# A four-layer hybrid decoder trunk on eight cores: a fourth weight buffer, the convolution taps moved ahead of the gelu and the gate product, a pair of output-projection tiles moved inside the first down tile, and the output stored in quarters

**Profile.** The page is one execution under the profiler, slowest core; times in us unless marked ns, Lnnn a source line. Parts: engine busy times, 40 slices in busy tenths (PEclk is TensorE's granted clock), DMA queues, the critical chain, the costliest instruction groups (busy, mean ns, idle before and its releaser), DMA issues.

```text
span 3300.3 us, 52193 instructions; the slowest of 8 cores (3246.4 to 3300.3 us)
## 1 busy us (share of the span) xinstructions
PE 2965.1 (90%) x16972; PEld 1343.9 (41%) x17280; DVE 2044.1 (62%) x3498; ACT 1653.3 (50%) x2441; POOL 665.9 (20%) x1184
## 2 busy tenths in 40 slices
PE   5589998989999898998989999998999988998987
PEld 2234444444444344444444444444444443443433
DVE  7557384676747557377664738467674755746553
ACT  6556264554636446365554626455463644635432
POOL 2112121131211212122121212113121121211210
PEclk8689999999999999999999999999999999999999
DMA  7568998978889898988889899887988987888686
GB/s 149 127 113 155 156 174 144 163 140 167 167 157 162 151 175 152 165 163 150 153 149 181 150 164 176 151 160 141 166 163 159 160 148 147 152 149 148 123 146 133
DMA packets 186869, 507.34 MB, mean 154 GB/s; under 512 B 52528, under 2 KB 57712, under 8 KB 179824
## 3 DMA queue, kind: packets, MB, share of 16 engines
q0 software_dynamic: 131312, 387.21, 72.7%
q1 hardware_dynamic: 55296, 116.78, 11.1%
HBM read 837.59 MB, written 53.48 MB: 270 GB/s over the span
## 4 chain that ended last, share of the span: by engine, by line
PE 65%; DMA 12%; DVE 8%; ACT 8%; issue 6%; SPq 1%; DVEq 0%; ACTq 0%; POOL 0%; POOLq 0%
PE ps L311 64%; DMA ring<-w_down 4%; DMA ring<-w_up 3%; DVE fcv L920 2%; ACT L641 2%; ACT fcv L629 2%; DMA u<-us 1%; DMA mring<-w_in 1%; ACT L644 1%; DMA us<-uT 1%; DMA out<-XB 1%; ACT grs L629 1%; DVE interm L912 1%; ACT rstd L629 1%; SPq L1435 1%
## 5 line engine op out<-in xcount | busy, mean ns | idle before, releaser
L311 PE MATMUL ps<-Af,ring 128*128 128x512 bf16 x5445 | 1280.9, 387 | 110.7 <-DMA ring<-w_up 36.2
L311 PEld LDWEIGHTS ps<-Af,ring 128*128 128x128 bf16 x5632 | 542.8, 99 | 781.7 <-issue 190.5
L311 PE MATMUL ps<-Am,mring 128*128 128x512 bf16 x2765 | 668.2, 393 | 69.0 <-DVE Am L912 52.8
L311 PE MATMUL ps<-interm,ring 128*128 128x512 bf16 x2767 | 630.9, 382 | 34.0 <-DMA ring<-w_down 30.7
L920 DVE SCALAR_TENSOR_TENSOR fcv<-ps,pp,fcv 128x511 f32<-128x511 f32 x704 | 523.9, 744 | 106.5 <-ACT cyb L854 103.4
L912 DVE TENSOR_TENSOR XB<-XB,ps 128x1024 f32<-128x1024 f32 (+1 forms) x192 | 165.7, 865 | 604.7 <-PE ps L311 504.2
L629 ACT ACTIVATE SQ<-XB 128x512 bf16<-128x512 f32 (+1 forms) x200 | 147.8, 762 | 717.7 <-DVE XB L912 651.0
L1335 POOL DMA_DIRECT2D ring<-w_up x352 | 188.8, 536 | 1362.7 <-PE ps L311 1312.3
L311 PEld LDWEIGHTS ps<-Am,mring 128*128 128x128 bf16 x2816 | 279.3, 100 | 432.1 <-issue 139.8
L311 PEld LDWEIGHTS ps<-interm,ring 128*128 128x128 bf16 x2816 | 276.4, 99 | 372.7 <-issue 50.5
L629 ACT ACTIVATE fcv<-fcv 128x512 f32<-128x512 f32 x355 | 224.7, 633 | 315.0 <-DVE fcv L920 312.5
(11 more groups left out here) (206 smaller groups left out, 2552.8 us busy)
## 6 DMA issues: line engine op xcount, KB each, us to landing
ring<-w_up POOLq DMA_DIRECT2D x352, 512.0 KB, 7.3
ring<-w_down POOLq DMA_DIRECT2D x128, 704.0 KB, 8.5
mring<-w_in POOLq DMA_DIRECT2D x288, 256.0 KB, 8.6
mring<-w_out POOLq DMA_DIRECT2D x128, 256.0 KB, 6.5
xs<-XB SPq DMA_DIRECT2D x48, 512.0 KB, 9.1
XB<-xs SPq DMA_DIRECT2D x12, 2048.0 KB, 12.6
Am<-hm SPq DMA_DIRECT2D x15, 1024.0 KB, 10.9
hm<-interm SPq DMA_DIRECT2D x13, 1024.0 KB, 14.8
```

Of the source, the lines that this page charges most:

```text
L311: return e.matmul(out, lhsT=lhsT, rhs=rhs, start=start, stop=stop, skip_group_check=True, **kw)
```

**Old kernel.**

| what | value |
|---|---|
| time, median of 3 runs | 3274.64 us (3274.28 to 3297.55) |
| profiled execution, its own time | 3301.86 us |
| its span, slowest core (4) | 3300.3 us |
| spans of the other cores | 3246.4 to 3293.8 us |
| granted TensorE clock, mean over the span, by core | 0.954 to 0.963 |
| busy: TensorE, VectorE, ScalarE, GpSimd | 2965.1, 2044.1, 1653.3, 665.9 us |
| share of 16 DMA engines: GpSimd's queue, SyncE's queue | 72.7%, 11.1% |

**Computes.**

```python
h = rmsnorm(x, attn_norm[l])
q, k, v, g, gk_low, s5_u, rg_x, rg_gate = split(h @ w_in[l])
y_gla = gla_mixer(q, k, v, g, gk_low, ...)     # gated linear attention in chunks of 64, 4 heads
y_s5 = rmsnorm(s5_mixer(s5_u, ...))            # diagonal complex state space, then a gated unit
y_rg = rmsnorm(rglru_mixer(rg_x, rg_gate, ...))  # depthwise conv of width 4, gated linear recurrence
x = x + concatenate([y_gla, y_s5, y_rg]) @ w_out[l]
h = rmsnorm(x, mlp_norm[l])
up, gv = split(h @ w_up[l])                    # 2 x 2816 columns
up = causal_dwconv(up, conv_w, conv_b)         # width 3
x = x + (gelu(up) * gv) @ w_down[l]
```

**Modification.**

1. `ring` has four buffers; tile q is loaded when tile q - 4 is finished, still from the same place of GpSimd's program, so each issue now fetches one tile further ahead.
2. On ScalarE affine of slot s comes before gelu of slot s - 1, on VectorE up_conv of slot s before gated of slot s - 1.
3. The projection pairs move from slots 21 to 24 to slots 22 to 25, with what follows them (ad, n2s, n2, the loads of the next tiles of `mring`, `Am<-hm`), all one slot later; the Ln/Exp visit goes from slot 26 to 27. The first pair stands inside down tile 0, between its first 20 matmuls and the two that wait for tt. The write of `Af` stays in slots 27 and 28.
4. The output is stored as four transfers of 512 KB with a semaphore each; each is issued when its two channel tiles are written, and ScalarE and VectorE, in the rounds that overwrite the buffer, wait for the quarter they overwrite and no longer for all.

```diff
-    ring = [A_("ring%d" % i, [128, NJ * 128], BF16) for i in range(3)]
+    ring = [A_("ring%d" % i, [128, NJ * 128], BF16) for i in range(4)]
...
-            elif s == 21:
+            elif s == 22:
                 dve(n, ('fm', 1, 1))
                 dve(n, ('n', 3))
                 oproj(n, 0)
                 oproj(n, 1)
-            elif 22 <= s <= 25:
-                i = s - 22
+            elif 23 <= s <= 26:
+                i = s - 23
...
                     for j in UPS:
+                        if i == 0 and j == 20 and n < NB:
+                            mix(n, s)
                         if i == 0 and j >= 20:
                             e.wait_ge(ff_dve.h, ff_dve.at(t, ('tt', j)))
...
+        def stored(n, i):
+            if n >= 14:
+                e.wait_ge(out_l[i].h, out_l[i].after(n - 13))
...
                 evict(n, 'v0', vtok[:, 0, :], M1)
+                stored(n, 3)
                 rg_tanh(n, 0)
...
-                if n >= 14:
-                    e.wait_ge(out_l.h, out_l.after(n - 13))
+                stored(n, 0)
                 for p in range(2):
                     pe(n, 'gk%d' % p)
...
                 mx_act.did(act(U(n, 0, 2), U(n, 2, 4), AF.Exp, scale=-1.0 / 16, bias=ln8[:]), n, 'eq')
+                stored(n, 2)
...
+                if t >= 0 and s < NJ:
+                    affine(t, s)
                 if t >= 0 and 1 <= s <= NJ:
                     gelu(t, s - 1)
                 if n < NB and s == NJ:
                     mix(n, s)
-                if t >= 0 and s < NJ:
-                    affine(t, s)
...
+                if n >= 14:
+                    e.wait_ge(out_l[1].h, out_l[1].after(n - 13))
                 mx_dve.did(tt_(Dv, Lc, mid, ALU.subtract), n, 'D')
...
-                if t >= 0 and 1 <= s < NJ:
-                    gated(t, s - 1)
                 if t >= 0 and s < NJ:
...
                     up_conv(t, s)
+                if t >= 0 and 1 <= s < NJ:
+                    gated(t, s - 1)
...
-            if q >= 3:
-                e.wait_ge(ff_pe.h, ff_pe.at((q - 3) // NQ, ('g', (q - 3) % NQ) if (q - 3) % NQ < NJ else ('d', (q - 3) % NQ - NJ)))
+            if q >= 4:
+                e.wait_ge(ff_pe.h, ff_pe.at((q - 4) // NQ, ('g', (q - 4) % NQ) if (q - 4) % NQ < NJ else ('d', (q - 4) % NQ - NJ)))
...
-                if t >= 0 and t * NQ + s + 3 < NB * NQ:
-                    ring_load(t * NQ + s + 3)
+                if t >= 0 and t * NQ + s + 4 < NB * NQ:
+                    ring_load(t * NQ + s + 4)
...
+        def out_store(t):
+            for i in H4:
+                e.wait_ge(n1_dve.h, n1_dve.at(t + 1, 2 * i + 1))
+                move(out_l[i], out_d[t % 4][:, 2 * i:2 * i + 2, :], XB[t % 2][:, 2 * i:2 * i + 2, :])
```

More of the change, by code:

```diff
@@ L246, in build_program @@
     ff_pe = Steps(sem("ff_pe"), [(s, j) for j in UPS for s in 'ug'] + [('d', i) for i in K8])
-    ff_act = Steps(sem("ff_act"), [x for j in range(NJ + 1) for x in ([('gelu', j - 1)] if j else []) + ([('a', j), ('cy', j)] if j < NJ else [])])
-    ff_dve = Steps(sem("ff_dve"), [('co', i) for i in H4] + [x for j in range(NJ + 1) for x in ([('tt', j - 1)] if j else []) + ([('s1', j), ('cr', j), ('s0', j)] if j < NJ else [])]
+    ff_act = Steps(sem("ff_act"), [x for j in range(NJ + 1) for x in ([('a', j), ('cy', j)] if j < NJ else []) + ([('gelu', j - 1)] if j else [])])
+    ff_dve = Steps(sem("ff_dve"), [('co', i) for i in H4] + [x for j in range(NJ + 1) for x in ([('s1', j), ('cr', j), ('s0', j)] if j < NJ else []) + ([('tt', j - 1)] if j else [])]
                    + [('add', i) for i in K8])
@@ L287, in q_after @@
     def q_after(q):
-        return rn_l[q % 3].h, rn_l[q % 3].after(q // 3 + 1)
-    up_of = lambda q: ring[q % 3][:, 0:2048].rearrange("p (k c) -> p k c", c=256)
-    dn_of = lambda q: ring[q % 3][:].rearrange("p (j c) -> p j c", c=128)
+        return rn_l[q % 4].h, rn_l[q % 4].after(q // 4 + 1)
+    up_of = lambda q: ring[q % 4][:, 0:2048].rearrange("p (k c) -> p k c", c=256)
+    dn_of = lambda q: ring[q % 4][:].rearrange("p (j c) -> p j c", c=128)
     wt = lambda w: mring[:, UNIT[w][0], :, :]
@@ L612, in tensor_program @@
                         n1_ones(t - 1, 7)
-                    mix(n, s)
+                    if t < 0 or s != NJ:
+                        mix(n, s)
                     at = SET_PE_0 if t < 0 else SET_PE
@@ L1399, in mix @@
                 tile_load(n, 'o5', (n, 'g3'))
-            elif s == 22:
+            elif s == 23:
                 tile_load(n, 'o6', (n, ('op', 0)))
                 tile_load(n, 'o7', (n, ('op', 1)))
-            elif s in (23, 24, 25) and n + 1 < NB:
-                for i, w in enumerate({23: ('rx0', 'rx1'), 24: ('rg0', 'rg1'), 25: ('u0', 'u1')}[s]):
-                    tile_load(n + 1, w, (n, ('op', 2 * (s - 22) + i)))
+            elif s in (24, 25, 26) and n + 1 < NB:
+                for i, w in enumerate({24: ('rx0', 'rx1'), 25: ('rg0', 'rg1'), 26: ('u0', 'u1')}[s]):
+                    tile_load(n + 1, w, (n, ('op', 2 * (s - 23) + i)))
         for i, (out, c0, c1) in enumerate(((identb, CC_ID, CC_ID + 128), (maskb, CC_MASK, CC_MASK + 128), (segb, CC_SEG, CC_SEG + 1024))):
@@ L1426, in pool_program @@
                     e.wait_ge(su_dve.h, su_dve.end(0))
-                    for q in range(3):
+                    for q in range(4):
                         ring_load(q)
-                if t >= 0 and t * NQ + s + 3 < NB * NQ:
-                    ring_load(t * NQ + s + 3)
+                if t >= 0 and t * NQ + s + 4 < NB * NQ:
+                    ring_load(t * NQ + s + 4)
     @block.sync
@@ L1460, in mix @@
                 move(x_l, XB[n % 2][:], x_d[n] if n < 4 else xs_d[n % 4])
-            elif s == 25 and n + 1 < NB:
+            elif s == 26 and n + 1 < NB:
                 e.wait_ge(mx_pe.h, mx_pe.at(n, ('op', 7)))
@@ L1479, in sync_program @@
                         move(bc_l, bc[:], bc_d[n // 4 + 1])
-                if s == 4 and t >= 0:
+                if s == 4 and 0 <= t <= 12:
                     e.wait_ge(n1_dve.h, n1_dve.end(t))
-                    if t <= 12:
-                        e.wait_ge(hs_l.h, hs_l.after(t + 2))
-                        move(hs_l, hm_d[(t - 1) % 4 if t > 0 else 2], interm[:, 14:22, :])
-                    else:
-                        move(out_l, out_d[(t - 1) % 4], XB[(t - 1) % 2][:])
+                    e.wait_ge(hs_l.h, hs_l.after(t + 2))
+                    move(hs_l, hm_d[(t - 1) % 4 if t > 0 else 2], interm[:, 14:22, :])
+                elif s == 4 and t > 12:
+                    out_store(t - 1)
                 if t < 0 and s == 0:
@@ L1499, in sync_program @@
                     move(xst_l, xs_d[t % 4][:, 2 * i:2 * i + 2, :], XB[t % 2][:, 2 * i:2 * i + 2, :])
-        e.wait_ge(n1_dve.h, n1_dve.end(NB))
-        move(out_l, out_d[3], XB[(NB - 1) % 2][:])
-        e.wait_ge(out_l.h, out_l.after(4))
+        out_store(NB - 1)
+        for i in H4:
+            e.wait_ge(out_l[i].h, out_l[i].after(4))
         e.wait_ge(xst_l.h, xst_l.after(48))
```

21 lines of the change are left out of this document (11 added, 10 removed).

**Predicted.** TensorE, busy 90% of the span, bounds the kernel; only its gaps and clock can give time back. Terms of 107, 21, 15, 7 and 3.5 make 153 us, 4.6%; that share off the 3274.6 median gives 3124 us, range 3055 to 3200.

**After the run.** The kernel now needs 3.9% less time.

The changed kernel takes 3155.8 us in the median of its runs, the kernel before, run beside it, 3281.6: ratio 0.9605, 95% interval [0.955, 0.9659]. The prediction was 3124 us in a range of 3055 to 3200. One of the four runs of the changed kernel, 3556.0 us, had one die granted a clock of 0.833 to 0.838 and is left out of the ratio; the median of the other three is 3151.3. The profiled execution took 3150.3 us, 151.6 less than the 3301.9 of the one before.

The account below looks back on a forecast made before the run.

Parts of the forecast that it names:

- (a): TensorE's gap before up tile 15, its weights late behind the block input: 65.3 us in 15 rounds, plus 24 of clock.
- (d): Down tile 6 waits for its weights: 30.7 us in 11 times, plus 5 of clock; the fourth buffer cures it.
- (c): The first projection pair waits 2.42 us for Am: 36.4 us in all, plus 20 of clock; the pair's move cures it.
- The clock: TensorE's lower clock behind gaps, in us: 24 for (a), 20 for (c), 5 for (d), 3 for (e).
- The end: At the program's end the last output quarter takes 3.4 us where the whole store took 6.9: 3.5 us go.
- 4.0 - 1.3 + 0.6 = 3.3 us a round: New short waits of half g on the gate product in slots 16 to 20: 50 us over 15 rounds.
- the 4.0: VectorE's and ScalarE's chain to the last fm, 42.6 us against TensorE's 38.6, would hold TensorE 4.0 us a round.
- - 1.3 + 0.6: Taps first take two gelus (1.3 us) out of the chain; gelu pushes the next table load back by 0.6.
- rival 2: Gate product behind up_conv holds half g in every slot from 13 on, 9.5 us a round: 3217 us; chance 0.09.
- (e): Rounds 13 and 14: first exps wait for the output store, 20.6 us plus 3 of clock; quarters leave 8.4.
- Transfers as the bound (1): Rival: transfers become the bound and waits for weights come back; about 3170 us, up to 3235; chance 0.12.
- Clock (3): Rival: a denser program is granted a lower TensorE clock, 270 us more, 3394 us; chance 0.04.

Follow-up runs that it names:

- experiment 1: The changed kernel with three ring buffers instead of four: ratio 0.997 to the kernel before, own time 3278.2 us.
- experiment 5: The kernel before with a fourth ring buffer and nothing else: ratio 0.9663, 3170.7 and 3175.0 us.
- experiment 9: The kernel before, three buffers, the 2 MB block input issued only once TensorE is through up tile 15: 3226.1 us in a single run, ratio 0.978.
- (3): The changed kernel with the projection pairs and what follows them back in their old slots: ratio 0.9644, own time 3169.6 us.
- experiment 2: The changed kernel with gelu and gate product ahead of the taps again, as before: ratio 0.9465, 3128.0 us in the median.
- experiment 12: The changed kernel as it is, run once more on the same chip as the runs beside it: 3166.0 us, ratio 0.9597.
- experiments 11: The changed kernel with gelu and gate product first in every slot and the output store at the head of slot 0: 3131.2 us, ratio 0.9499.
- experiment 4: The changed kernel with the output stored whole again instead of in quarters: ratio 0.9616.
- experiment 7: The changed kernel with output quarters 0 and 1 issued in slot 2, ahead of the loads of u, and 2 and 3 in slot 4: ratio 0.9648.
- experiment 10: The changed kernel with all output quarters of rounds 13 and 14 issued at the head of SyncE's slot 0: ratio 0.9599, own time 3166.6 us.

**Why the prediction came out, step by step.**

**Right, and shown.** The fourth buffer cures (a) and (d) (experiments 1 and 5), and (a) is the block input's doing (9). The pair starts at once and at full speed (trace after, (c)). The clock: 42 us against 52. The end: 3.8 us against 3.5. Of new waits for weights I kept 15 us a kernel; the trace has 4.8, and `mring<-w_in` at 1.5 where it had 3.1. In the layer changes one wait became shorter (`KT` 9.0 for `WH` 12.4, each in three times) and one appeared (1.9 to 2.2 us for `XB` in three of its six times; before, `XB` had 3.6 in three): near the 0 taken (the sizes, not each mechanism).

The pair's place and the order of taps work on each other. Beside the new order the pair's move is worth 13 us by the ratios, not resolved (3). Beside the old order only the pair and the quarters lie between experiments 5 and 2: 0.9663 against 0.9465, with intervals that don't touch, 65 us by the ratios and 45 by the times themselves (3170.7 and 3175.0 against 3128.0). With some 11 us for the quarters, 34 to 54 are left for the pair, an estimate from these runs; the prediction had 36.4 + 20.

**The step that failed: "4.0 - 1.3 + 0.6 = 3.3 us a round".** The trace has 3.1, but this is luck: two errors cancel.

First, the 4.0. It set VectorE's 42.6 us against TensorE's 38.6 up to the start of the pair in its *old* place. The same change puts 20 matmuls, 4.3 us, ahead of the pair, and the deadline is 42.9: nothing is left to wait for. I had used these 4.3 us for (c) alone. With the pair in its old place the figure was not far off: in experiment 5 TensorE waits 0.65 us for the gate product and 2.43 for the pair, 3.1 against 4.0. Experiment 2, the change without its new order, has the pair in its new place; there TensorE waits once for the gate product in round 7, 0.67 us before half g of tile 20, `interm` is at 18.4 us in the whole span, and the pair waits for nothing. (The 37.2 us that I called VectorE's own work contain short pauses: its busy time in that window is 34.69. The length of the chain is right all the same.)

Second, the sign of "- 1.3 + 0.6". TensorE needs the gate product, not the taps. The next lines are VectorE and ScalarE of the changed kernel in slot 19:

```profile
1631.00 0.75 DVE L929 SCALAR_TENSOR_TENSOR fcv<-ps,pp,fcv 128x511 f32<-128x511 f32 x1 [1.57 <-ACT cyb L863]
1631.85 0.16 DVE L921 TENSOR_TENSOR fcv<-fcv,corr 128x2 f32<-128x2 f32 x1
1631.93 0.74 DVE L929 SCALAR_TENSOR_TENSOR fcv<-ps,pp,fcv 128x510 f32<-128x510 f32 x1
1632.59 0.68 DVE L921 TENSOR_TENSOR interm<-fcv,ps 128x512 bf16<-128x512 f32 x1
...
1628.77 1.28 ACT L645 ACT_TABLE_LOAD   x1
1630.07 0.78 ACT L633 ACTIVATE fcv<-ps,pp 128x512 f32<-128x512 f32 x1
1630.74 0.15 ACT L863 COPY cyb<-ps 128x2 f32<-128x2 f32 x1
```

The table visit ends at 1630.05 with its last load. ScalarE then does affine and `cyb` of tile 19 before gelu of tile 18, and VectorE the three tap steps of tile 19, which wait for that `cyb`, before the gate product of tile 18: it starts at 1632.59, 2.5 us after the visit's end, and TensorE's half g of tile 20 follows at 1633.41. In experiment 2 gelu of tile 18 comes first after the same visit, from 1621.28 on, and the gate product of tile 18 starts 0.8 us after the visit's end:

```profile
1622.08 0.69 DVE L925 TENSOR_TENSOR interm<-fcv,ps 128x512 bf16<-128x512 f32 x1 [1.11 <-ACT fcv L635]
...
1622.91 5.44 PE L314 MATMUL ps<-Af,ring 128*128 128x512 bf16 x24 [0.67 <-DVE interm L925]
```

The `interm` rows of the two traces differ by 44.7 - 18.4 = 26.3 us (44.5 - 17.7 = 26.8 between experiments 12 and 11), 1.8 a round, of the 35 that experiments 11 and 12 differ by; what the other 9 are is not shown. So rival 2 had the mechanism, tt behind up_conv, and its place, with 1.8 us a round instead of the 6.2 on top of mine. With its base of 4.0 gone it could not reach the time it gave.

**The step (e), "I take it to land by 2780".** That is 8 us after the issue. It took 14.4, so of 10.1 us 8.2 stayed (and 6.0 in the second store), at the first quarter and not at the last. The quarters were worth 5 to 7 us in the middle, not 12 + 3 (20.6 of before, or 22.5 of experiment 4, against 15.2). The prediction gives no working for its 8 us. Two other places gain nothing: in experiment 7 the last quarters come late behind `u`, in experiment 10 `us` and `u` come late behind quarters that were not yet written. Which of the transfers in flight holds which, and whether some other place would gain, these runs don't tell.

**Rivals.** Transfers as the bound (1): not here, with 4.8 us in the row of ring<-w_up at 76.3% busy; but with three buffers 105 us of waits for weights stay (experiment 1), and around the store TensorE waits for transfers too. One reading behind this rival was loose: of its two windows only the one with a DMA share of 0.97 has TensorE at full clock; the one with 0.60 has 0.88. Clock (3): not in the profiled run, with 0.976 to 0.983 granted on the eight cores. The Trainium skill (TensorE: Matmul & The Clock Gate, Seeing it yourself) has 13/16 of full clock for dense matmuls on three or more cores of a die; this run doesn't agree, and the run of 3556 us, with a die at 0.833, comes near it.

**The size of the whole.** Between the two profiled executions 151.6 us went, where the sum said 153. By the runs beside one another it is 3281.6 - 3151.3 = 130.3 us (without the run of 3556 us), and by the ratio 4.0%, against 4.6% predicted. The profiled execution of before, 3301.9, was 20 us above the median of these runs, that of the changed kernel 1 us below its own; so part of the close match of the two sums is the draw of the executions. The forecast of 3124 us started from an earlier median, 3274.6, and was 32 us below the 3155.8 of all four runs, 27 below the 3151.3.

**What to carry to other kernels.**

When one change both shortens a chain and moves its deadline, set the chain against the new deadline before you book a wait; I booked one against the old. In an order of steps on one engine look for the step that another engine waits for and put it ahead of steps that wait for something late themselves: of each pair (gate product, taps) ask which has its inputs already. A cure that is bought with memory can sometimes be had in part by holding back one large transfer: here 72 us of the fourth buffer's 110, in a single run. One that blocks a stream of smaller loads belongs where the stream has room, and it moves only if it is given something to wait for. The same holds the other way round: a transfer put early in an engine's program holds up all that stand behind it until its own inputs are there.

**What the hardware showed that I had not expected.**

The issue of transfers itself can take long: the eight `u<-us`, with no wait of the program among them, took 3.88 us on SyncE in the changed kernel (6.20 in experiment 12) and 15.61 us behind two output quarters, and the last quarters stood behind them. What held them is not shown. And with GpSimd's queue keeping the engines busier, 76.3 against 72.7%, the median time of a 512 KB `ring` load to landing grew only from 7.3 to 8.0 us; but the tile whose load was issued 1.5 us behind a single 2 MB transfer started 13.2 us after that issue, and 8.95 us with that transfer held back (experiment 9).
